# Gate tiles, first scores and exponentials put in another order in the layers of a one-core kernel

## Chip, cores and metric

One Trainium2 chip, one core. The metric is the device time of one execution in microseconds, as the median of several runs; lower is better. A profiled execution gives the trace from which all rows below are read.

## What is computed

The reference takes 256 tokens of 1024 features through two hybrid layers, then one mixer of another kind, then a mixture of 64 experts. All is float32. The change touches the two hybrid layers only. Cut to what matters, one such layer is:

```python
def hybrid_layer(x, norm_g, w_in, conv_w, conv_b, rg_wr, ..., w_out):
    h = rms_norm(x, norm_g)
    z = h @ w_in                      # rg_x, rg_gate, q, k_c, v_c, k_s, v_s, k_w, v_w, nsa_gate, br_gate
    y_a = rg_lru(causal_depthwise_conv(rg_x, conv_w, conv_b), rg_wr, rg_br, rg_wi, rg_bi, rg_lam)
    y_a = y_a * jax.nn.silu(rg_gate)
    y_b = nsa(q, k_c, v_c, k_s, v_s, k_w, v_w, br_gate, q_g, k_g, ...)
    y_b = y_b * jax.nn.silu(nsa_gate)
    return x + jnp.concatenate([y_a, y_b], axis=-1) @ w_out
```

`rg_lru` makes two gates r and i from the convolved features by block-diagonal products, a = exp(-8 r softplus(-lam)), u = sqrt(1 - a^2) * (i x), and scans h = a h + u over the tokens. `nsa` is attention with three branches: over compressed keys (15 blocks of 32 tokens, through a small two-layer network), over selected blocks and over a window. The results of the branches are weighted by gates and summed. With 256 tokens the selected and the window branch see all earlier tokens.

## The kernel before

The core's engines run in parallel, each in the order of its own queue, with counting semaphores between them. `layers_part` writes out, for each engine and each of the two layers, one fixed order of work; there is no planner. The eight PSUM banks are B[0] to B[7]. The activations lie with features on the partitions (`ht`, 8 chunks) and all 256 tokens in the free dimension; token-major results are made in two halves of 128 tokens (m = 0, 1).

The work around the change, with its line numbers:

- TensorE first makes q, the keys and values and the features of the recurrence (L542, L608), then transposes q and k (L618, L620). `compress(1, q)` (L592) is the rest of the first layer of the compression network for the values. `fold_compressed` (L599) adds its partial sums.
- `lru_gate(g, i)` (L624) makes the small block-diagonal gates of the recurrence from `cv`, the convolution that VectorE computes (L870, L872). ScalarE turns them into tanh in `gate` (L441), into `tr` for g = 0 and `ti` for g = 1. Both sets lie in B[2] and B[3], so the second waits until ScalarE has read the first (`tr_ready`).
- `score(n)` (L641), n = 0 to 3: scores of the pairs (branch, half) in `STEPS` = (0,0), (1,0), (0,1), (1,1). VectorE masks them and takes the row maximum (`mask(n)`, L883, L889, semaphore `masked`). ScalarE exponentiates (`exps(n)`, L449, eight activations). TensorE then turns the probabilities in twelve groups, `turn_p(k)` (L653), all through bank B[2], each waiting until ScalarE has copied the group before (`take_p(k)`, L456, `pt_ready`). `weigh(k)` (L663) multiplies group k with the values into B[3]. Groups 0 and 1 belong to n = 0, 2 and 3 to n = 1, 4 to 7 to n = 2, 8 to 11 to n = 3. The first `weigh` of a later n waits until VectorE has taken the sum before out of B[3] (`take`, L893 to L904, `o_taken`).
- `rg_gate(b)` on TensorE (L548) makes two tiles of 128 features of the large gate, eight products each with 256 tokens, into the two halves of B[0]. ScalarE's `rg_gate` (L460) makes the tanh, VectorE's `rg_gate` (L914) the product (`sgr_ready`); then B[0] is free for the next two tiles. `nsa_gate(m)` (L542, ScalarE L465, VectorE L919) uses B[0] in the same way afterwards.
- The compressed keys: the second compression layer on TensorE (L707) waits for `hid_ready` from VectorE (L923). VectorE normalizes and rotates the keys (L927 to L942) and copies the values into a block-diagonal matrix (`vbd`, L932), GpSimd makes the root (L372). TensorE transposes the keys (L718), ScalarE copies them (`kct`, L487), TensorE makes the compressed scores (L733).
- The recurrence: ScalarE makes `aa` = exp (L479), then `tr` = tanh (L491, `th_ready`), VectorE the squares (L946, L948, `uq_in`), ScalarE the square root (L495, with a load of its tables before it and one after it), VectorE the scan (L953 to L957) and `ya` (L973).
- `out_of_rg(m, h)` (L674): four products of `cv` with the output weights into B[4 + 2m + h]; `out_of_nsa` (L678) adds the other four.

SyncE issues the loads. Those for the next layer, or in the last layer for the mixer, wait for `comp1_made`, `rgg_done`, `nsag_done` and `out_done`. After the layers and the mixer it loads the experts' weights (L2128 and on) into the same buffers.

## Time and profile before

| | us |
|---|---|
| median of 3 runs | 1461.92 |
| lowest and highest | 1459.65, 1462.1 |
| the profiled execution | 1454.42 |
| its span in the trace | 1452.4 |

In the trace the two layers lie from the start to about 325 us, the mixer up to about 500 us, and the experts from there to the end. A span is the time from the first to the last instruction of the execution; the time of the execution has a little around it. Times in the rows below are microseconds from the start of the span. PE is TensorE, DVE VectorE, ACT ScalarE, POOL GpSimd and SP SyncE; a trailing q means the queue that issues. L542 is line 542 of the kernel. Matmul ends are modelled, and neighbouring groups overlap at their ends.

### The profile page before, as it was taken

Reading aid. Unit: us, or ns where it says so; the run is one execution under the profiler, and the core shown is the slowest. Engines: PE = TensorE matmul, PEld = TensorE weight load, DVE = VectorE, ACT = ScalarE, POOL = GpSimd, SP = SyncE. Lnnn points to the kernel's source line nnn. Section 1 sums busy time; section 2 is a strip of 40 time slices with the busy share of each in tenths; the row PEclk is TensorE's granted clock in tenths of the full one; section 3 lists DMA queues with packets and bytes.
Section 4 is the critical chain, followed back from the end, with each engine's and each line's share of the span. In section 5 each row is a group of like instructions: output and inputs, shape, how many; then the busy total and the mean of one; then the engine's idle time right before and its main releaser. Section 6 shows DMA issues by size and latency. Waiting matters only on the chain.

```text
span 1452.4 us, 35611 instructions
## 1 busy us (share of the span) xinstructions
PE 1081.7 (74%) x15890; PEld 776.2 (53%) x15890; DVE 344.1 (24%) x993; ACT 216.1 (15%) x598; POOL 68.3 (5%) x120
## 2 busy tenths in 40 slices
PE   7999999999999879865665665566566566656665
PEld 4785578545886658644443444444444444444443
DVE  2562256311663451111101110111011111111111
ACT  1172117200442011100000000000000000000000
POOL 1100010000112100000000000000000000000000
PEclk9999999999999899989888988888987888888898
DMA  9752245134110299999999999999999999999997
GB/s 287 266 169 71 90 150 199 30 116 132 58 60 4 81 429 417 426 430 431 429 431 430 430 431 430 431 430 430 430 430 430 430 430 430 430 430 430 431 429 312
DMA packets 69028, 463.39 MB, mean 319 GB/s; under 512 B 14789, under 2 KB 18278, under 8 KB 44390
## 3 DMA queue, kind: packets, MB, share of 16 engines
q1 hardware_dynamic: 64784, 459.77, 76.6%
q10 hardware_dynamic: 4182, 2.71, 0.7%
q8 instruction: 49, 0.80, 0.2%
q14 instruction: 13, 0.11, 0.0%
HBM read 461.41 MB, written 1.05 MB: 318 GB/s over the span
## 4 chain that ended last, share of the span: by engine, by line
DMA 54%; PE 8%; issue 1%; DVE 0%; ACT 0%; SPq 0%; POOLq 0%; DVEq 0%; POOL 0%
DMA weight_slots<-in_exp_w_down_dram 54%; PE bank L2377 4%; PE bank L2368 1%; PE bank L2360 1%; PE bank L2342 0%; PE bank L2328 0%; PE bank L2394 0%; ACT work_region L2298 0%; SPq L2212 0%; DVE normed_features L2499 0%; PE bank L2348 0%; DVE tokens L2577 0%; POOLq L2252 0%; DVE tokens L2562 0%; DVE tokens L2559 0%
## 5 line engine op out<-in xcount | busy, mean ns | idle before, releaser
L2368 PE MATMUL bank<-weight_slots,work_region 128*32 128x128 f32 x5120 | 180.2, 300 | 123.0 <-DMA weight_slots<-in_exp_w_up_dram 100.8
L2368 PEld LDWEIGHTS bank<-weight_slots,work_region 128*32 128x32 f32 x5120 | 155.2, 121 | 149.6 <-DMA weight_slots<-in_exp_w_up_dram 110.7
L2377 PE MATMUL bank<-weight_slots,work_region 128*32 128x256 f32 x1376 | 111.8, 479 | 87.8 <-DMA weight_slots<-in_exp_w_down_dram 87.8
L2368 PE MATMUL bank<-work_region 128*32 128x128 f32 x2560 | 92.3, 305 | 61.2 <-DMA work_region<-in_exp_w_up_dram 51.2
L2377 PEld LDWEIGHTS bank<-weight_slots,work_region 128*32 128x32 f32 x1376 | 58.2, 132 | 128.2 <-issue 87.7
L2368 PEld LDWEIGHTS bank<-work_region 128*32 128x32 f32 x2560 | 79.6, 123 | 74.5 <-DMA work_region<-in_exp_w_up_dram 56.3
L2298 ACT COPY work_region<-bank 128x256 f32<-128x256 f32 x64 | 23.8, 372 | 599.8 <-PE bank L2377 599.8
L2534 DVE TENSOR_SCALAR work_region<-work_region 128x128 f32<-128x128 f32 x128 | 38.5, 344 | 281.7 <-PE bank L2385 281.7
L542 PE MATMUL bank<-weight_slots,normed_features 128*128 128x512 f32 (+2 forms) x288 | 99.7, 503 | 1.9 <-DVE normed_features L813 1.9
L2377 PE MATMUL bank<-work_region 128*32 128x256 f32 x672 | 57.6, 496 | 47.4 <-DMA work_region<-in_exp_w_down_dram 44.9
L2545 DVE TENSOR_TENSOR work_region<-work_region,bank 128x128 f32<-128x128 f32 x64 | 23.9, 373 | 281.4 <-PE bank L2368 281.4
L2394 PE MATMUL bank<-work_region 32*128 32x256 f32 x1024 | 79.6, 425 | 6.2 <-issue 0.5
L542 PEld LDWEIGHTS bank<-weight_slots,normed_features 128*128 128x128 f32 x288 | 54.2, 190 | 41.7 <-issue 37.2
L2542 DVE SCALAR_TENSOR_TENSOR work_region<-work_region,bank 128x128 f32<-128x128 f32 x64 | 18.5, 289 | 228.9 <-ACT work_region L2284 228.9
L2377 PEld LDWEIGHTS bank<-work_region 128*32 128x32 f32 x672 | 29.0, 135 | 68.6 <-issue 50.2
L2394 PEld LDWEIGHTS bank<-work_region 32*128 32x128 f32 x1024 | 50.3, 202 | 26.3 <-ACT work_region L2298 22.7
L2253 POOL COPY work_region<-work_region 128x256 f32 x60 | 24.0, 400 | 829.9 <-PE bank L2368 779.8
L1413 PE MATMUL bank<-normed_features,weight_slots 128*128 128x256 f32 x224 | 49.4, 380 | 0.0
L2284 ACT ACTIVATE work_region<-bank 128x128 f32<-128x128 f32 x64 | 17.7, 277 | 210.6 <-PE bank L2368 210.6
L1413 PEld LDWEIGHTS bank<-normed_features,weight_slots 128*128 128x128 f32 x224 | 42.2, 190 | 5.6
L548 PE MATMUL bank<-normed_features,weight_slots 128*128 128x256 f32 x192 | 42.4, 379 | 0.0
L548 PEld LDWEIGHTS bank<-normed_features,weight_slots 128*128 128x128 f32 x192 | 36.1, 190 | 5.4 <-issue 0.8
(439 smaller groups left out, 1238.1 us busy)
## 6 DMA issues: line engine op xcount, KB each, us to landing
weight_slots<-in_exp_w_up_dram SPq DMA_DIRECT2D x43, 2048.0 KB, 41.0
weight_slots<-in_exp_w_down_dram SPq DMA_DIRECT2D x43, 2048.0 KB, 40.5
weight_slots<-in_exp_w_gate_dram SPq DMA_DIRECT2D x43, 2048.0 KB, 41.5
work_region<-in_exp_w_gate_dram SPq DMA_DIRECT2D x21, 2048.0 KB, 41.5
work_region<-in_exp_w_up_dram SPq DMA_DIRECT2D x21, 2048.0 KB, 40.8
work_region<-in_exp_w_down_dram SPq DMA_DIRECT2D x21, 2048.0 KB, 40.4
weight_slots<-in_w_in_dram SPq DMA_DIRECT2D x16, 2048.0 KB, 10.4
weight_slots<-in_w_out_dram SPq DMA_DIRECT2D x6, 2048.0 KB, 8.2
```

What stands on the lines that cost most here:

```text
L542: mm = nc.tensor.matmul(out, ht[:, c, m * P:(m + 1) * P], w[:, c, cols], start=c == 0, stop=c == KC - 1)
L548: mm = nc.tensor.matmul(out, w[:, c, cols], ht[:, c, :], start=c == 0, stop=c == KC - 1)
L1413: mm = nc.tensor.matmul(out, w[:, c, cols], ht[:, c, :], start=c == 0, stop=c == KC - 1)
L2253: nc.gpsimd.tensor_copy(xt[b], x_sorted[:, :, bass.ds(at, BLK)]).then_inc(Q["xt_ready"], 1)
L2284: nc.scalar.activation(th, B[4][:, 0:P], ACT.Tanh, scale=0.5).then_inc(Q["gate_tanh"], 1)
L2298: nc.scalar.copy(y, B[7][:, 0:256]).then_inc(Q["y_ready"], 1)
L2368: mm = nc.tensor.matmul(B[bank][BLK * j:BLK * (j + 1), 0:P], x[:, c], w[u][:, c, j * P:(j + 1) * P], start=c == 0, stop=c == KC - 1, tile_ ...
L2377: mm = nc.tensor.matmul(B[7][BLK * j:BLK * (j + 1), 0:256], hidt[u][:, BLK * k:BLK * (k + 1)], w_down[u][:, k, j * 256:(j + 1) * 256], sta ...
L2394: mm = nc.tensor.matmul(B[j][:, m * 256:(m + 1) * 256], sgt[u][r, m], y[r], start=False, stop=True, skip_group_check=True, tile_position=( ...
L2534: ins = V.tensor_scalar(sel_gate[:, m], const("slot_of"), p, g, ALU.is_equal, ALU.mult)
L2542: V.scalar_tensor_tensor(th, th, 1.0, B[4][:, 0:P], ALU.add, ALU.mult).then_inc(Q["hid_half"], 1)
L2545: V.tensor_tensor(by_row(hid), in_order(th), in_order(B[5][:, 0:P]), ALU.mult).then_inc(Q["hid_ready"], 1)
```

## The change

It changes the written order in `layers_part`, on three engines, and adds no work.

- TensorE: `compress(1, ...)` goes ahead of `score(0)`, and `score(1)` follows at once, ahead of the small gates. `rg_gate(b)` is split into `rg_tile(i)`: tile 0 goes behind the fold, ahead of the second set of small gates, tile 1 behind that set and ahead of `turn_p(0)`, tile 2 behind `score(2)` (which itself moves ahead of `turn_p(2)`) and ahead of `turn_p(2)`, tile 3 behind `turn_p(3)`. The second compression goes behind `turn_p(0)`. The transpose of the compressed keys goes behind `weigh(1)`. Half of `out_of_rg(0, 0)`, with its waits, goes ahead of `turn_p(7)`.
- ScalarE: `rg_gate(0)` goes ahead of `aa`, `take_p(1)` ahead of `exps(1)`, `take_p(2)` ahead of the copies of the compressed keys.
- VectorE: `rg_gate(0)` goes between the copies into `vbd` and the rest of the key chain.

```diff
--- before.py
+++ after.py
@@ -473,19 +473,19 @@
                 nc.scalar.activation(tc, compressed_hidden, ACT.Tanh, scale=0.5).then_inc(S["comp1_tanh"], 1)
                 gate(1, ti, S["ti_ready"])
                 take_p(0)
+                rg_gate(0)
                 act.wait_ge(S["c_ready"], 2)
                 act.wait_ge(S["tr_ready"], was("tr_ready") + CT)
                 for i in range(CT):
                     nc.scalar.activation(aa[:, i], tr[:, i], ACT.Exp, bias=lam[:, 11, i:i + 1], scale=lam[:, 11, i:i + 1])\
                         .then_inc(S["aa_ready"], 1)
+                take_p(1)
                 exps(1)
-                rg_gate(0)
-                take_p(1)
+                take_p(2)
                 act.wait_ge(S["kc_transposed"], was("kc_transposed") + 1)
                 for g in range(NG):
                     r = slice(64 * g, 64 * g + 64)
                     nc.scalar.copy(kct[r, g, 0:NB], B[1][r, 256:256 + NB]).then_inc(S["kct_ready"], 1)
-                take_p(2)
                 act.wait_ge(S["aa_ready"], was("aa_ready") + CT)
                 for i in range(CT):
                     nc.scalar.activation(tr[:, i], tr[:, i], ACT.Tanh, bias=lam[:, 10, i:i + 1], scale=lam[:, 10, i:i + 1])\
@@ -625,10 +625,10 @@
                     if i % 2:
                         mm.then_inc(S["lru_gates_done"], 1)
 
-                def rg_gate(b):
-                    for i in (2 * b, 2 * b + 1):
-                        mm = features(B[0][:, i % 2 * T:(i % 2 + 1) * T], chunk(RGG_S, 512), slice(i * P, (i + 1) * P))
-                    mm.then_inc(S["rgg_done"], 1)
+                def rg_tile(i):
+                    mm = features(B[0][:, i % 2 * T:(i % 2 + 1) * T], chunk(RGG_S, 512), slice(i * P, (i + 1) * P))
+                    if i % 2:
+                        mm.then_inc(S["rgg_done"], 1)
 
                 def nsa_gate(m):
                     tokens(m, B[0][:, :], chunk(NSAG_S, 512), slice(0, 512)).then_inc(S["nsag_done"], 1)
@@ -669,8 +669,8 @@
                         mm = nc.tensor.matmul(B[1][:, g * 256:(g + 1) * 256], pct[:, m, g], vbd[:, g], start=True, stop=True)
                     mm.then_inc(S["cmp_out"], 1)
 
-                def out_of_rg(m, h):
-                    for k in range(CT):
+                def out_of_rg(m, h, some=range(CT)):
+                    for k in some:
                         nc.tensor.matmul(B[4 + 2 * m + h][:, :], cv[:, k, m * P:(m + 1) * P], w_out_c[h][:, k, :], start=k == 0, stop=False)
 
                 def out_of_nsa(m, h):
@@ -685,45 +685,47 @@
                                                 yb[:, m, 2 * k:2 * k + 2].rearrange("p h d -> p (h d)"), ident)
                     t.then_inc(S["yb_transposed"], 1)
 
-                pe.wait_ge(S["qkt_ready"], was("qkt_ready") + 2)
-                score(0)
                 pe.wait_ge(mem["w1_loaded"][1], weights)
                 for q in range(4):
                     mm = compress(1, q)
                 mm.then_inc(S["comp1_made"], 1)
+                pe.wait_ge(S["qkt_ready"], was("qkt_ready") + 2)
+                score(0)
+                pe.wait_ge(S["qkt_ready"], was("qkt_ready") + 4)
+                score(1)
                 pe.wait_ge(mem["small_in"], weights * 9)
                 pe.wait_ge(S["cv_ready"], was("cv_ready") + CT)
                 for i in range(CT):
                     lru_gate(0, i)
                 fold_compressed()
-                pe.wait_ge(S["qkt_ready"], was("qkt_ready") + 4)
-                score(1)
+                pe.wait_ge(loaded[RGG_S], weights)
+                rg_tile(0)
                 pe.wait_ge(S["tr_ready"], was("tr_ready") + CT)
                 for i in range(CT):
                     lru_gate(1, i)
+                rg_tile(1)
+                pe.wait_ge(S["ti_ready"], was("ti_ready") + CT)
+                turn_p(0)
                 pe.wait_ge(S["hid_ready"], was("hid_ready") + 1)
                 for v in range(2):
                     for g in range(NG):
                         mm = nc.tensor.matmul(B[1][0:NB, (v * NG + g) * HD:(v * NG + g + 1) * HD], hc[:, v, g * NB:(g + 1) * NB], w2[:, v],
                                               start=True, stop=True)
                 mm.then_inc(S["comp2_done"], 1)
-                pe.wait_ge(S["ti_ready"], was("ti_ready") + CT)
-                turn_p(0)
-                pe.wait_ge(loaded[RGG_S], weights)
-                rg_gate(0)
                 turn_p(1)
                 weigh(0)
+                pe.wait_ge(S["masked"], was("masked") + 2)
+                score(2)
+                pe.wait_ge(S["sgr_ready"], was("sgr_ready") + 1)
+                rg_tile(2)
+                turn_p(2)
+                weigh(1)
                 pe.wait_ge(S["kc_ready"], was("kc_ready") + 1)
                 pe.wait_ge(S["vbd_ready"], was("vbd_ready") + 1)
                 nc.tensor.transpose(B[1][:, 256:256 + NB], kc[0:NB].rearrange("p g d -> p (g d)"), ident[0:NB, 0:NB])\
                     .then_inc(S["kc_transposed"], 1)
-                turn_p(2)
-                weigh(1)
-                pe.wait_ge(S["masked"], was("masked") + 2)
-                score(2)
                 turn_p(3)
-                pe.wait_ge(S["sgr_ready"], was("sgr_ready") + 1)
-                rg_gate(1)
+                rg_tile(3)
                 weigh(2)
                 weigh(3)
                 pe.wait_ge(S["kct_ready"], was("kct_ready") + NG)
@@ -747,6 +749,11 @@
                     for g in range(NG):
                         t = nc.tensor.transpose(B[1][:, (1 - m) * 256 + g * P:(1 - m) * 256 + (g + 1) * P], pc[:, m, g], ident)
                     t.then_inc(S["pc_transposed"], 1)
+                pe.wait_ge(S["masked"], was("masked") + 4)
+                pe.wait_ge(S["ya_ready"], was("ya_ready") + CT)
+                for h in range(2):
+                    pe.wait_ge(loaded[WO_S[h]], second)
+                out_of_rg(0, 0, range(0, 2))
                 turn_p(7)
                 weigh(6)
                 pe.wait_ge(S["sgn_ready"], was("sgn_ready") + 1)
@@ -755,11 +762,7 @@
                 pe.wait_ge(S["pct_ready"], was("pct_ready") + 2)
                 compressed_out(0)
                 turn_p(8)
-                pe.wait_ge(S["masked"], was("masked") + 4)
-                pe.wait_ge(S["ya_ready"], was("ya_ready") + CT)
-                for h in range(2):
-                    pe.wait_ge(loaded[WO_S[h]], second)
-                out_of_rg(0, 0)
+                out_of_rg(0, 0, range(2, CT))
                 turn_p(9)
                 weigh(8)
                 pe.wait_ge(S["o_taken"], was("o_taken") + 3)
@@ -932,6 +935,7 @@
                         ins = V.tensor_scalar(vbd[32 * j:32 * j + NB, g, j * HD:(j + 1) * HD],
                                               B[1][0:NB, (NG + g) * HD:(NG + g + 1) * HD], 0.5, None, ALU.mult)
                 ins.then_inc(S["vbd_ready"], 1)
+                rg_gate(0)
                 dve.wait_ge(S["kc_rstd"], was("kc_rstd") + 1)
                 after(V.tensor_tensor(kn, kn, shape(rsk[0:NB].unsqueeze(2), NB, NG, HD), ALU.mult))
                 after(V.tensor_tensor(kn, kn, shape(gain_c[0:NB].unsqueeze(1), NB, NG, HD), ALU.mult))
@@ -940,7 +944,6 @@
                 V.tensor_tensor(kbn[:, :, 0:8], kn[:, :, 8:16], es[:, :, 0:8], ALU.mult)
                 after(V.tensor_tensor(kbn[:, :, 8:16], kn[:, :, 0:8], es[:, :, 8:16], ALU.mult))
                 V.tensor_tensor(kn[:, :, 0:ROPE], kan[:, :, 0:ROPE], kbn, ALU.add).then_inc(S["kc_ready"], 1)
-                rg_gate(0)
                 xt = xc[:, :, CONV_W - 1:]
                 dve.wait_ge(S["aa_ready"], was("aa_ready") + CT)
                 after(V.tensor_tensor(xt, aa, aa, ALU.mult))
```

## Rows read from the trace of the kernel before

**Rows 1.** The page, part 4: chain that ended last, share of span.

```profile
DMA 54%; PE 8%; issue 1%; DVE 0%; ACT 0%; SPq 0%; POOLq 0%; DVEq 0%; POOL 0%
```

**Rows 2.** SyncE's issue queue: start, us, queue, line, operation, transfer, count.

```profile
33.40 9.14 SPq L275 DMA_DIRECT2D weight_slots<-in_w_in_dram  x2
...
500.08 0.34 SPq L2128 DMA_DIRECT2D weight_slots<-in_exp_w_up_dram  x1
```

**Rows 3.** Windows: length, busy of PE, PEld, DVE, ACT, POOL, clock, DMA share, GB/s.

```profile
80.00:118.00 38.00, 36.58 (x216) 29.27 (x216) 24.53 (x81) 25.47 (x75) 0.88 (x2) 1.00 0.28 91
```

**Rows 4.** Timeline of TensorE, layer 0: start, us, line, operation, count, [idle before <-releaser].

```profile
67.06 1.16 PE L641 MATMUL bank<-work_region 64*128 64x128 f32 x16 [0.29 <-ACT work_region L434]
68.15 1.08 PE L592 MATMUL bank<-weight_slots,work_region 128*30 128x128 f32 x32
71.19 1.97 PE L624 MATMUL bank<-work_region 128*128 128x256 f32 x8 [1.96 <-DVE work_region L872]
72.99 0.53 PE L599 MATMUL bank<-const_rows,work_region 128*128 128x32 f32 x4
73.44 1.16 PE L641 MATMUL bank<-work_region 64*128 64x128 f32 x16
...
77.50 0.62 PE L707 MATMUL bank<-work_region 128*15 128x64 f32 x8 [0.97 <-DVE work_region L923]
```

**Rows 5.** Timeline of TensorE, later in layer 0, and one row of layer 1.

```profile
115.91 0.63 PE L653 MATMUL bank<-const_rows,normed_tokens 128*128 128x128 f32 x4 [1.42 <-ACT work_region L456]
...
126.33 3.60 PE L674 MATMUL bank<-weight_slots,work_region 128*128 128x512 f32 x8
...
130.21 1.00 PE L663 MATMUL bank<-work_region 128*128 128x64 f32 x8
...
219.22 1.97 PE L624 MATMUL bank<-work_region 128*128 128x256 f32 x8 [1.96 <-DVE work_region L872]
```

**Rows 6.** Timeline of TensorE, middle of layer 0.

```profile
87.46 0.23 PE L718 MATMUL bank<-const_rows,work_region 15*128 15x15 f32 x1
...
88.11 1.00 PE L663 MATMUL bank<-work_region 128*128 128x64 f32 x8
89.04 2.00 PE L641 MATMUL bank<-work_region 64*128 64x256 f32 x16
90.97 0.66 PE L653 MATMUL bank<-const_rows,work_region 128*128 128x128 f32 x4
91.46 7.07 PE L548 MATMUL bank<-normed_features,weight_slots 128*128 128x256 f32 x32
98.37 1.90 PE L663 MATMUL bank<-work_region 128*128 128x64 f32 x16
```

**Rows 7.** Timeline of ScalarE, layer 0.

```profile
79.38 0.58 ACT L456 COPY work_region<-bank 128x512 f32<-128x512 f32 x1 [0.75 <-PE bank L653]
...
84.53 0.39 ACT L449 ACTIVATE work_region<-work_region 128x128 f32<-128x128 f32 x1
...
87.73 0.35 ACT L487 COPY work_region<-bank 64x15 f32<-64x15 f32 x2 [0.36 <-PE bank L718]
...
88.79 2.07 ACT L491 ACTIVATE work_region<-work_region 128x256 f32<-128x256 f32 x4
```

**Rows 8.** Timeline of VectorE, layer 0.

```profile
79.25 0.27 DVE L927 TENSOR_SCALAR work_region<-bank 15x128 f32<-15x128 f32 x1
...
80.07 1.80 DVE L932 TENSOR_SCALAR work_region<-bank 15x64 f32<-15x64 f32 x8
...
90.97 1.23 DVE L948 SCALAR_TENSOR_TENSOR work_region<-work_region 128x1024 f32<-128x1024 f32 x1 [2.23 <-ACT work_region L491]
...
95.49 0.69 DVE L899 TENSOR_TENSOR work_region<-bank,work_region 128x512 f32<-128x512 f32 x1
...
129.03 0.69 DVE L899 TENSOR_TENSOR work_region<-bank,work_region 128x512 f32<-128x512 f32 x1
```

**Rows 9.** Windows, a stretch of the mixer; columns as in rows 3.

```profile
480.00:484.00 4.00, 4.00 (x68) 3.77 (x67) 0.85 (x2) 0.37 (x1) 0.00 (x0) 0.50 0.00 0
```

## The prediction

> **What bounds the kernel now.** I read the chain of work that ended last first. Weight transfers of the experts hold 54% of it [rows 1], and SyncE issues the first of them at 500.08 us, when the work in front of the experts lets go of its buffers [rows 2]. Nothing before that moment waits for this stream. So the layers stand wholly ahead of a stage of fixed length: a microsecond won or lost in a layer is a microsecond at the end, and there are two layers.
>
> Within a layer I asked which engine has waits. In the stretch from 80 to 118 us TensorE is busy 36.58 of 38 us at a granted clock of 1.00, VectorE 24.53 and ScalarE 25.47 [rows 3]. TensorE is therefore the bound, and its idle places are the prize. Its timeline shows them in layer 0: 0.29 us ahead of the first score, 1.96 us ahead of the products of the convolution, 0.97 us ahead of the second compression and 1.42 us ahead of a turned group [rows 4, 5]. Layer 1 has the same wait of 1.96 us, 148.03 us later [rows 5]. Most of the rest of the layer, TensorE has a product to run while ScalarE and VectorE work through their own long chain. That cover is what this change redistributes.
>
> **The change, part by part.** All times are those of layer 0 in the trace. For TensorE I count from the start of one group to the start of the next, since groups overlap at their ends.
>
> *Compression and both scores ahead of the convolution.* A score costs 1.09 us (67.06 to 68.15), the compression about 1.08 [rows 4]. Three in a row from 66.8 end near 70.0. But the first product needs VectorE's convolution, which none of this moves, so it still starts at 71.19 [rows 4]. The wait of 1.96 shrinks to some 1.2 to 1.5 us; the second score no longer stands behind it. That is a gain of about 1.1 us of TensorE's later order, counted below.
>
> *Gate tiles between the small gates and the first turned group.* Two tiles took 6.91 us (91.46 to 98.37), so one is 3.46 [rows 6]. Four small gates are 1.80 (71.19 to 72.99) and the fold 0.45 (72.99 to 73.44) [rows 4]. The new order gives 71.19 + 1.80 + 0.45 + 3.46 + 1.80 + 3.46 = 82.16 for the start of the first turned group. ScalarE's second set of gates starts behind the first two small gates, about 78, takes no more than the 2.07 of four other activations of this size [rows 7], and is hidden by the second tile. The weights of the tile are now wanted at 73.4. Their transfer is in the pair whose issue begins at 33.40, 40 us earlier [rows 2], so I take nothing for this wait; the bounds are 0 and, if it landed only when the second compression ran before, 4.1 us in layer 0 alone (77.50 against 73.4) [rows 4].
>
> *From the first turned group to the third.* The group's last transpose ends 0.66 us after its start [rows 6], at 82.8. The second compression (0.62 us [rows 4]) runs meanwhile. ScalarE's copy takes 0.58 [rows 7], so the next group starts near 83.5, with a wait of about 0.5 us on TensorE. Then come a turned group of 0.45, a weighing of 0.93 (88.11 to 89.04) and the third score of 1.93 (89.04 to 90.97) [rows 6]: TensorE stands at 86.8. Here it meets an added wait, `sgr_ready`, in front of tile 2. Behind it are queued turned groups 2 and 3 and the transpose of the compressed keys. The path to it: second compression ends at 83.2, VectorE's key statistics and eight copies take 2.62 (79.25 to 80.07 + 1.80 = 81.87) [rows 8], its gate product 0.69, as another 128x512 product does [rows 8]; 86.6. It is met with 0.2 us to spare, so I cost it at nothing; without that cover each further delay of VectorE counts fully. Tile 2 then ends at 90.26.
>
> *The exponentials later on ScalarE.* After the copy at 83.4 ScalarE has the gate's tanh (0.58, as a copy of its size), four decays (2.07, as four of that size [rows 7]), a copy (0.58) and eight exponentials of 0.39 (one is shown in [rows 7]; 3.1 in all): it is through at 89.7 or a little sooner. TensorE wants them at 90.26. Hidden by tile 2, with some 0.6 us of slack.
>
> *What is late next: the tanh of the decays.* In the new order ScalarE must first copy the turned compressed keys. TensorE reaches their transpose after a turned group (0.45) and a weighing (0.93), so near 91.65; its 0.23 us end at 91.88 [rows 6]. ScalarE's copies began 0.04 us after that end in the trace (87.73 [rows 7] against 87.46 + 0.23 [rows 6]) and take about 0.3, so the tanh starts at 92.2, not at 88.79 [rows 7]. This is the shift that decides: 3.4 us. The bounds: without the 0.5 us wait above 2.9; with another 0.4 of signal delays and missed slack 3.8.
>
> *Where the 3.4 us go.* From the tanh a chain without slack runs through VectorE (square root's input at 90.97, mask, first weighted sum, which ends at 95.49 + 0.69 = 96.18 [rows 8]), ScalarE's square root, the third set of exponentials, VectorE's scan and compressed scores, the fourth mask, the fourth set of exponentials, the tanh of the first NSA gate and the copy on which TensorE waited before at 115.91 [rows 5]. All of it moves by 3.4. In the kernel before, it ran behind two gate tiles (91.46 to 98.37 [rows 6]). Now one tile is left there. TensorE ends it at 92.3 + 3.46 = 95.8 and then has nothing until the weighted sum leaves its bank at 96.18 + 3.4 = 99.6: a new wait of 3.8 us, and the weighing starts 1.2 us later than at 98.37 [rows 6]. Everything saved before is lost here.
>
> *Half of the output product moved ahead.* The group of eight takes 3.60 us [rows 5], half of it 1.8. Moved in front of the turned group at 115.91 it fills part of a wait, but does not shorten it: the group waits for ScalarE, now until 115.91 + 3.4 = 119.3. Later TensorE has 1.8 us less to do ahead of the weighing that was at 130.21 [rows 5]. That weighing also needs VectorE's bank, free at 129.03 + 0.69 = 129.72 [rows 8]; only 130.21 - 129.72 = 0.49 less a signal, say 0.45, is given back, and a wait of about 1.3 us stands where the half was. So the half-product is also cover taken from a place that needed it.
>
> *The queues.* SyncE's waits on the compression and on the last gate tile are satisfied a little earlier, that on the second NSA gate 3 us later; the loads behind them are for the next layer's or the mixer's stages and I take nothing for them. GpSimd's root for the compressed keys moves with the second compression and runs beside VectorE's copies.
>
> *The sum.* 3.4 - 0.45 = 2.95 us per layer, 5.9 for two. The profiled execution took 1454.42 us (span 1452.4), so it would take 1460.3. The median of the runs shown stands 7.5 above that execution, for reasons no row tells; I add the difference to the median: 1461.92 + 5.9 = 1467.8. By the bounds of the shift, 2.45 to 3.35 a layer, 1466.8 to 1468.6.
>
> **The rivals.**
>
> *Faster: TensorE's own order sets the end.* The change fills waits of 0.29, 0.97, 1.42 and about half of 1.96 [rows 4, 5], less the new 0.5: some 3.1 us a layer, 6.2 in all, which gives 1455.7. It needs the tanh to start early enough that the weighing behind tile 3 finds its bank free at 95.8, that is by 92.2 - 3.8 = 88.4; the kernel breaks even when the shift is 0.45, with a tanh at 89.2. For it speaks that the tiles go to real waits. Against it: two and a half gate tiles now stand ahead of the transpose on which the tanh waits, and their 3.46 us each are measured. Chance 0.10.
>
> *No difference: the shift is half as long.* Within 0.2% (2.9 us, about what a measurement of this kernel can tell from no change) it needs a net loss under 1.45 us a layer, a tanh before 90.7. This would be so if ScalarE could reach the tanh without the transposed keys, or if the small groups overlap with the tiles more than start-to-start distances show. Time 1463.4 with a shift of 1.2. Chance 0.14.
>
> *Slower still: the clock falls in the new wait.* In the trace TensorE's granted clock is at its upper level of 2.4 GHz through the layers, waits of 1.4 to 2 us included [rows 3, 5]. Later, after sparse small products, it is at 0.50, the level of 1.2 GHz, for whole stretches [rows 9]. The new wait of 3.8 us is longer than any in the layers. Four microseconds at 0.50 do two of work, so one such stretch behind each new wait costs 2 us a layer: 1467.8 + 4 = 1471.8. It decides when the granted clock behind tile 3 reads below 1.00. The Trainium skill's page "TensorE: Matmul & The Clock Gate", section "HAM oscillation — how this bites in real kernels", states that waits between groups of matmuls can drop the clock again and again, so that each group begins at half rate; it speaks against a change that gathers idle time in one place. The layers' rows do not show it. Chance 0.12.
>
> **How the numbers follow.** The forecast has 0.64, the slower rival 0.12, no difference 0.14, faster 0.10. So faster by over 0.2% 0.10, within 0.2% 0.14, slower 0.76. The range starts from 1466.8 to 1468.6, takes in the spread of the runs (1459.65 to 1462.1) and the clock rival above, and a part of the half shift below: 1463.5 to 1472.5.
>
> **What would show it.** Right, if the trace after has the first turned group near 82.2, the tanh of the decays near 92, TensorE waiting some 3.8 us for VectorE's bank behind tile 3, about 1.5 us for ScalarE at 119, and about 1.3 us for VectorE ahead of the weighing at 133, in both layers, and the experts' first issue near 506. Wrong, if tile 3 is followed by the weighing without a wait, if the tanh comes before 90.7, or if `sgr_ready` or the tile's weights hold TensorE ahead of tile 0 or 2, which would make it slower than forecast.

## The result: 0.7% slower

The changed kernel takes 1471.03 us in the median of five runs (1467.86 to 1474.97), against 1459.94 for the kernel before, measured beside it (1458.71 to 1462.1). The ratio is 1.0070, with a 95% interval of 1.0050 to 1.0089, so about 10 us more (the two medians lie 11.09 us apart). The forecast was 5.9 us more, 1467.8 against a median before of 1461.92; the measured time lies in its range.

The profiled execution of the changed kernel took 1474.97 us, with this span (first line of the page):

```profile
span 1473.0 us, 35611 instructions
```

The first issue for the experts on SyncE's queue comes at 516.90, where it came at 500.08 [rows 2]:

```profile
516.90 0.34 SPq L2131 DMA_DIRECT2D weight_slots<-in_exp_w_up_dram  x1
```

Now TensorE's timeline, layer 0, with one row of layer 1 at the end. Columns are start, us, line, operation, count and, in brackets, the idle time before and its releaser. This execution reaches the first gate product 1.30 us later than the profile before (72.49 against 71.19), which is its start and not the change; I subtract it in all comparisons.

```profile
72.49 1.97 PE L624 MATMUL bank<-work_region 128*128 128x256 f32 x8 [1.43 <-DVE work_region L875]
...
83.38 0.60 PE L653 MATMUL bank<-const_rows,normed_tokens 128*128 128x128 f32 x4
...
88.07 3.72 PE L548 MATMUL bank<-normed_features,weight_slots 128*128 128x256 f32 x16
...
93.65 3.62 PE L548 MATMUL bank<-normed_features,weight_slots 128*128 128x256 f32 x16
101.09 2.56 PE L663 MATMUL bank<-work_region 128*128 128x64 f32 x16 [3.83 <-DVE work_region L902]
103.44 3.57 PE L735 MATMUL bank<-work_region 128*128 128x32 f32 x16
...
107.85 3.79 PE L641 MATMUL bank<-work_region 64*128 64x256 f32 x16
...
123.73 0.60 PE L653 MATMUL bank<-const_rows,normed_tokens 128*128 128x128 f32 x4
...
137.56 1.10 PE L663 MATMUL bank<-work_region 128*128 128x64 f32 x8 [1.12 <-DVE work_region L902]
...
226.67 1.97 PE L624 MATMUL bank<-work_region 128*128 128x256 f32 x8 [1.43 <-DVE work_region L875]
```

From 72.49 to 226.67 a layer takes 154.18 us; it was 148.03 [rows 4, 5]. That is 6.15 us a layer, 12.3 for two. The rest of the 20.6 us between the two spans is the 1.30 of the start, 3.8 of an experts' stage that was longer (from the first issue to the end 956.1 against 952.3) and the remaining 3.2 of the mixer. The change does not touch the mixer's or the experts' stage, and another execution of the changed kernel, shown below, has both within 2 us of the kernel before.

Three waits stand where the prediction put them, or near. Ahead of the first gate product 1.43 us are left of 1.96 [rows 4]. The weighing behind tile 3 waits 3.83 us for VectorE's sum (L902), and the weighing at 137.56 waits 1.12 us. But the rows behind 101.09 show a second thing: two weighings take 2.56 us instead of 1.90 [rows 6], the compressed scores (L735) 3.57, the eight pairs of scores (L641) 3.79 instead of 2.00 [rows 6]. These groups are the same work. The granted clock says why. These are windows of the same trace: length, busy time of PE, PEld, DVE, ACT, POOL, clock, DMA share, GB/s.

```profile
98.00:101.00 3.00, 0.00 (x0) 0.00 (x0) 2.90 (x16) 2.94 (x6) 0.00 (x0) 1.00 0.74 228
101.00:102.00 1.00, 0.91 (x8) 0.91 (x9) 0.97 (x2) 1.00 (x6) 0.00 (x0) 1.00 1.03 403
104.00:112.00 8.00, 8.00 (x37) 6.50 (x37) 7.66 (x21) 1.76 (x5) 0.00 (x0) 0.50 0.08 29
```

```profile
256.00:266.00 10.00, 10.00 (x48) 8.77 (x47) 9.59 (x22) 3.93 (x14) 0.00 (x0) 0.50 0.29 108
```

In the first window TensorE has nothing to do and the clock stays at 1.00. About a microsecond after work has come back it falls to 0.50, the lower of its two levels (1.2 GHz), and stays there till about 112.6 although TensorE is busy without a gap. Layer 1 repeats it from 256 to 266. In the kernel before, the clock stood at 1.00 over the same work [rows 3].

ScalarE and VectorE, layer 0, show the chain that ends in that wait: the copies of the compressed keys, the tanh of the decays (L491) behind them, and at the end VectorE's sum (L902).

```profile
93.26 0.36 ACT L488 COPY work_region<-bank 64x15 f32<-64x15 f32 x2 [0.42 <-PE bank L725]
93.64 2.08 ACT L491 ACTIVATE work_region<-work_region 128x256 f32<-128x256 f32 x4
```

```profile
100.35 0.69 DVE L902 TENSOR_TENSOR work_region<-bank,work_region 128x512 f32<-128x512 f32 x1
```

The tanh starts at 93.64, so at 92.34 on the clock of the trace before, against 88.79 [rows 7]: 3.55 us later. The sum ends at 101.04, 99.74 on that clock, against 96.18 [rows 8]: 3.56 later. The shift passes through unchanged.

### The profile page after: what moved, and what is told of

Same layout as the page of the kernel before. It is cut to its first block, busy times and chain, and to the rows that moved or that the text cites. A ratio compares the mean times of both kernels' runs of the same rounds, so it can differ in the third digit from the quotient of the medians.

```text
span 1473.0 us, 35611 instructions
## 1 busy us (share of the span) xinstructions
PE 1100.4 (75%) x15890; PEld 786.2 (53%) x15890; DVE 344.2 (23%) x993; ACT 217.3 (15%) x598; POOL 68.3 (5%) x120
## 4 chain that ended last, share of the span: by engine, by line
DMA 52%; PE 9%; issue 1%; DVE 1%; ACT 0%; SPq 0%; POOLq 0%; DVEq 0%; POOL 0%
DMA weight_slots<-in_exp_w_down_dram 52%; PE bank L2380 5%; PE bank L2371 2%; PE bank L2363 1%; PE bank L2397 1%; PE bank L2345 0%; ACT work_region L2301 0%; SPq L2215 0%; DVE normed_features L2502 0%; PE bank L2351 0%; DVE tokens L2580 0%; POOLq L2255 0%; DVE normed_features L2479 0%; DVE tokens L2562 0%; DVE tokens L2565 0%
## 5 line engine op out<-in xcount | busy, mean ns | idle before, releaser
L2380 PE MATMUL bank<-weight_slots,work_region 128*32 128x256 f32 x1376 | 117.6, 499 | 90.4 <-DMA weight_slots<-in_exp_w_down_dram 90.3
L542 PE MATMUL bank<-weight_slots,normed_features 128*128 128x512 f32 (+2 forms) x288 | 101.3, 509 | 1.7 <-DVE normed_features L816 1.7
L542 PEld LDWEIGHTS bank<-weight_slots,normed_features 128*128 128x128 f32 x288 | 54.8, 192 | 42.4 <-issue 37.9
```

Of the source, the lines that this page charges most:

```text
L542: mm = nc.tensor.matmul(out, ht[:, c, m * P:(m + 1) * P], w[:, c, cols], start=c == 0, stop=c == KC - 1)
L2380: mm = nc.tensor.matmul(B[7][BLK * j:BLK * (j + 1), 0:256], hidt[u][:, BLK * k:BLK * (k + 1)], w_down[u][:, k, j * 256:(j + 1) * 256], sta ...
```

## The experiments

The theory after the result has two parts. First, the new order starts the tanh of the decays too late, and takes away one of the two gate tiles that covered the chain behind it; this costs some 3 us a layer. Second, the wait that this leaves brings the clock down, and the slow stretch costs some 3 us more. The rivals: the loss is the late chain alone, with the low clock hidden under waits; or it lies in the gate tiles in front or the exponentials. For all runs I also give the time from the first gate product of layer 0 to that of layer 1, which is free of the start and of the later stages.

### Keep TensorE busy in the wait

```diff
                 turn_p(3)
+                features(B[0][:, T:2 * T], chunk(RGG_S, 512), slice(3 * P, 4 * P))
                 rg_tile(3)
```

> The changed kernel with gate tile 3 computed twice, so that eight redundant products (3.46 us) run where TensorE waited 3.83 us for VectorE's bank. Theory (the clock falls because of that wait, and the slow stretch behind it costs about 3 us a layer on top of the later chain): the wait shrinks to about 0.4 us, the granted clock stays at 1.00 through the layers, the chain of ScalarE and VectorE is not moved, each layer is some 3 us shorter than in the changed kernel, 1464 to 1466 us in all. Rival (the loss is the later chain alone, the low clock hides under waits): the time stays at 1470 to 1471, or rises where the added products stand in the way.

Measured: 1464.45 us in the median, 1.0022 of the kernel before (1.0005 to 1.0038). The changed kernel stood at 1.0070, so by the two ratios eight more products a layer make it some 7 us faster. TensorE's timeline, and two windows with the columns as above:

```profile
71.11 1.97 PE L624 MATMUL bank<-work_region 128*128 128x256 f32 x8 [1.42 <-DVE work_region L876]
...
99.72 2.00 PE L663 MATMUL bank<-work_region 128*128 128x64 f32 x16 [0.38 <-DVE work_region L903]
...
119.39 0.63 PE L653 MATMUL bank<-const_rows,normed_tokens 128*128 128x128 f32 x4 [1.45 <-ACT work_region L456]
...
133.24 1.10 PE L663 MATMUL bank<-work_region 128*128 128x64 f32 x8 [1.11 <-DVE work_region L903]
...
222.35 1.97 PE L624 MATMUL bank<-work_region 128*128 128x256 f32 x8 [1.42 <-DVE work_region L876]
```

```profile
100.00:116.00 16.00, 15.99 (x96) 11.25 (x96) 13.74 (x42) 6.61 (x24) 0.00 (x0) 1.00 0.37 132
251.00:267.00 16.00, 15.99 (x94) 11.24 (x95) 13.97 (x42) 6.61 (x24) 0.00 (x0) 1.00 0.38 132
```

The wait for the same sum is 0.38 us, the clock is 1.00 in both layers, and two weighings take 2.00 us. A layer takes 151.24 us, which is 2.94 less than the changed kernel and 3.21 more than the kernel before. The weighing starts as long after the first gate product as in the changed kernel (28.61 and 28.60 us), so the added products delay nothing. So the 6.15 us of a layer split into 3.21 for the order and 2.94 for the clock. The wait of 1.45 us at 119.39, which the prediction expected and the changed kernel did not show, is there again: at the lower clock TensorE itself had come too late for it (123.73 without a wait). That is the larger part of why some 10 us at half clock cost only 2.94: from the weighing to the next large group (L542) TensorE takes 12.28 us in the changed kernel and 7.69 here, and the wait takes up 1.45 of these 4.59.

### The tanh of the decays first

```diff
                         .then_inc(S["aa_ready"], 1)
+                act.wait_ge(S["aa_ready"], was("aa_ready") + CT)
+                for i in range(CT):
+                    nc.scalar.activation(tr[:, i], tr[:, i], ACT.Tanh, ...).then_inc(S["th_ready"], 1)
                 take_p(1)
                 exps(1)
                 take_p(2)
...
-                act.wait_ge(S["aa_ready"], was("aa_ready") + CT)
-                for i in range(CT):
-                    nc.scalar.activation(tr[:, i], tr[:, i], ACT.Tanh, ...).then_inc(S["th_ready"], 1)
                 take_p(3)
```

> The changed kernel with ScalarE's tanh of the decays directly behind the decays, ahead of the third copy and the second exponentials. Theory (the start of this tanh sets the chain that ends at the weighing behind tile 3): the wait of 3.83 us goes, replaced by about 0.9 us ahead of turned group 2 and 1.5 us ahead of turned group 4; the clock stays at 1.00; about 1461 to 1463 us. Rival (the gate tiles in front, or the exponentials' place, cost the time whatever the tanh does): 1468 to 1471.

Measured: 1464.44 us, 1.0027 of the kernel before (1.0014 to 1.0040), a little above what was expected. TensorE's timeline and the tanh on ScalarE:

```profile
72.94 1.97 PE L624 MATMUL bank<-work_region 128*128 128x256 f32 x8 [1.44 <-DVE work_region L875]
...
93.22 0.66 PE L653 MATMUL bank<-const_rows,work_region 128*128 128x128 f32 x4 [1.00 <-ACT work_region L449]
...
103.87 0.83 PE L653 MATMUL bank<-const_rows,normed_tokens 128*128 128x128 f32 x4 [1.46 <-ACT normed_tokens L449]
...
222.65 1.97 PE L624 MATMUL bank<-work_region 128*128 128x256 f32 x8 [1.43 <-DVE work_region L875]
```

```profile
87.53 2.08 ACT L484 ACTIVATE work_region<-work_region 128x256 f32<-128x256 f32 x4
```

The tanh starts at 87.53 and the weighing behind tile 3 has no wait any more. The two waits that were expected, for the second exponentials and the third, are 1.00 and 1.46 us. A layer takes 149.71 us, 1.68 more than before. That the clock would stay at 1.00 was a miss. It fell for some 3 us in both layers (in layer 1 from 254.4), though no wait is longer than 1.5 us, and this may be why the time lies above the expected one:

```profile
104.00:107.00 3.00, 3.00 (x16) 2.25 (x18) 2.46 (x6) 0.89 (x2) 0.00 (x0) 0.54 0.77 287
```

So the tanh's place sets the wait behind tile 3. With the gate tiles in front where the change put them, a layer is 1.53 us shorter than at full clock with the late tanh (151.24), in spite of the short low stretch. How the remaining 1.68 split between the two new waits and that stretch was not measured.

### Tile 2 back beside tile 3

```diff
-                pe.wait_ge(S["sgr_ready"], was("sgr_ready") + 1)
-                rg_tile(2)
                 turn_p(2)
...
                 turn_p(3)
+                pe.wait_ge(S["sgr_ready"], was("sgr_ready") + 1)
+                rg_tile(2)
                 rg_tile(3)
```

> The changed kernel with gate tile 2 moved back beside tile 3, behind turned group 3. Theory (cover taken away): TensorE waits some 2.6 us for the exponentials ahead of turned group 2, but two tiles again cover the chain, the tanh starts about 1 us sooner, the wait behind the tiles falls to about 0.5 us; the clock stays up; a layer is still about 2 us longer than before, 1463 to 1465 us. Rival (tile 2's place does not matter): 1470 to 1471.

Measured: 1464.91 us, 1.0025 of the kernel before (1.0013 to 1.0037). TensorE's timeline:

```profile
73.07 1.97 PE L624 MATMUL bank<-work_region 128*128 128x256 f32 x8 [1.43 <-DVE work_region L875]
...
91.23 0.66 PE L653 MATMUL bank<-const_rows,work_region 128*128 128x128 f32 x4 [2.52 <-ACT work_region L449]
...
100.75 2.00 PE L663 MATMUL bank<-work_region 128*128 128x64 f32 x16 [0.37 <-DVE work_region L902]
...
223.38 1.97 PE L624 MATMUL bank<-work_region 128*128 128x256 f32 x8 [1.43 <-DVE work_region L875]
```

The idle time moves to another place, 2.52 us ahead of turned group 2, and the wait behind the tiles falls to 0.37. Layer 0 takes 150.31 us, 2.28 more than before and 0.93 less than at full clock with tile 2 forward (151.24). Counted from the first gate product, the tanh starts 0.91 us sooner than in the changed kernel, which fits these 0.93. So tile 2's own place is worth about 0.9 us of the order's cost, and most of it stays.

That the clock would stay up was a miss here as well. It fell in both layers, for some 3 us in layer 0 and some 7 us in layer 1, though the wait of 2.52 us lies more than 12 us earlier and the wait directly ahead is 0.37. Windows of this run, columns as above:

```profile
104.00:108.00 4.00, 4.00 (x23) 3.27 (x24) 3.86 (x8) 0.81 (x2) 0.00 (x0) 0.57 0.95 364
256.00:260.00 4.00, 4.00 (x18) 2.80 (x18) 3.69 (x11) 0.89 (x2) 0.00 (x0) 0.50 0.54 198
```

### The front part alone

In the kernel before, only the compression and both first scores go ahead of the convolution's products:

```diff
-                pe.wait_ge(S["qkt_ready"], was("qkt_ready") + 2)
-                score(0)
                 pe.wait_ge(mem["w1_loaded"][1], weights)
                 for q in range(4):
                     mm = compress(1, q)
                 mm.then_inc(S["comp1_made"], 1)
+                pe.wait_ge(S["qkt_ready"], was("qkt_ready") + 2)
+                score(0)
+                pe.wait_ge(S["qkt_ready"], was("qkt_ready") + 4)
+                score(1)
...
                 fold_compressed()
-                pe.wait_ge(S["qkt_ready"], was("qkt_ready") + 4)
-                score(1)
```

> The kernel before with only the first part of the change: compression, then both first scores, ahead of the convolution's products. Theory (the products wait for VectorE either way, and the next wait is for ScalarE's first exponentials): the wait ahead of the products falls from 1.96 to about 1.4 us, the wait ahead of the second compression grows by as much as was saved, and the time is that of the kernel before within 0.1%. Rival (filling a TensorE wait is worth its length): 1.1 us a layer, about 2 us faster.

Measured: 1460.99 us, 0.9994 of the kernel before (0.9981 to 1.0007): no difference. TensorE's timeline:

```profile
72.85 1.97 PE L624 MATMUL bank<-work_region 128*128 128x256 f32 x8 [1.44 <-DVE work_region L872]
...
79.17 0.62 PE L707 MATMUL bank<-work_region 128*15 128x64 f32 x8 [1.43 <-DVE work_region L923]
...
220.91 1.97 PE L624 MATMUL bank<-work_region 128*128 128x256 f32 x8 [1.42 <-DVE work_region L872]
```

The wait ahead of the second compression grows from 0.97 [rows 4] to 1.43 us, and a layer takes 148.06 us. The first product still waits for the convolution, and the second compression for VectorE's L923, whose input ScalarE makes behind its exponentials: it starts 6.32 us after the first product, where it was 6.31. A wait that ends on another engine's time can be filled, but the time comes back only if what stands behind it can also start sooner.

This profile also shows the low clock in layer 0, without any long wait ahead of it. In layer 1 it does not fall, and there too the layer is as long as before: from its first gate product to the mixer's first product 106.10 us against 106.08. So the low stretch does not hide a gain.

```profile
104.00:108.00 4.00, 4.00 (x22) 2.88 (x22) 3.76 (x11) 1.19 (x3) 0.00 (x0) 0.63 0.90 343
```

### Half of the output product alone, and without it

In the kernel before, only the half moves ahead of turned group 7:

```diff
+                pe.wait_ge(S["masked"], was("masked") + 4)
+                pe.wait_ge(S["ya_ready"], was("ya_ready") + CT)
...
+                out_of_rg(0, 0, range(0, 2))
                 turn_p(7)
...
                 turn_p(8)
-                pe.wait_ge(S["masked"], was("masked") + 4)
-                pe.wait_ge(S["ya_ready"], was("ya_ready") + CT)
...
-                out_of_rg(0, 0)
+                out_of_rg(0, 0, range(2, CT))
```

> The kernel before with only half of the output product moved ahead of turned group 7. Theory: it fills the wait of 1.42 us there, a wait of about 1.2 us appears ahead of the weighing that needs VectorE's bank, a layer takes 147.7 us against 148.03. Rival (filling the wait is worth its length): 146.6 us a layer.

A single execution, 1460.02 us beside runs of the kernel before from 1454.07 to 1464.84, which says nothing; the trace does. TensorE's timeline:

```profile
73.18 1.97 PE L624 MATMUL bank<-work_region 128*128 128x256 f32 x8 [1.96 <-DVE work_region L873]
...
131.87 1.10 PE L663 MATMUL bank<-work_region 128*128 128x64 f32 x8 [1.12 <-DVE work_region L900]
...
220.98 1.97 PE L624 MATMUL bank<-work_region 128*128 128x256 f32 x8 [1.95 <-DVE work_region L873]
```

The wait of 1.42 us [rows 5] is gone, one of 1.12 us stands ahead of the later weighing, and a layer takes 147.80 us, 0.23 less than before. The half is worth 0.2 us and not its 1.8.

The opposite, on the kernel with tile 3 twice: the output product again in one piece.

```diff
-                out_of_rg(0, 0, range(0, 2))
                 turn_p(7)
...
-                out_of_rg(0, 0, range(2, CT))
+                out_of_rg(0, 0)
```

> The changed kernel with tile 3 computed twice, as in the run before with that, and the output product of four again in one piece behind turned group 8. Theory (the half moved ahead stands in a wait for ScalarE, and takes cover from the weighing behind it): the wait ahead of turned group 7 grows from 1.45 to about 3.2 us, the wait of 1.11 us ahead of the weighing at the end goes, a layer takes about 151.7 us against 151.24. Rival (a moved half is worth its 1.72 us): 153 us a layer.

A single execution, 1460.34 us. The wait is 3.17 us, as expected, and the weighing's wait is gone. But the clock fell behind this wait, and in layer 1 elsewhere, so the length of layer 0 (153.23 us) is not that of the order alone. TensorE's timeline, with three rows of layer 1, and a window of layer 0:

```profile
121.29 1.03 PE L653 MATMUL bank<-const_rows,normed_tokens 128*128 128x128 f32 x4 [3.17 <-ACT work_region L456]
...
226.25 1.97 PE L624 MATMUL bank<-work_region 128*128 128x256 f32 x8 [1.42 <-DVE work_region L875]
...
274.52 0.63 PE L653 MATMUL bank<-const_rows,normed_tokens 128*128 128x128 f32 x4 [0.21 <-ACT work_region L456]
...
335.87 0.22 PE L1405 MATMUL bank<-const_rows,mixer_param_rows 34*128 34x34 f32 x1 [1.10 <-PEq L1015]
```

```profile
121.00:125.00 4.00, 3.71 (x14) 3.15 (x15) 0.40 (x1) 1.27 (x4) 0.00 (x0) 0.57 0.01 4
```

Layer 1 gives the size. Its low stretch, 258 to 265 us, lies ahead of turned group 7, which still waits 0.21 us for ScalarE and starts 48.27 us after the first gate product, as with the half moved ahead (48.27 in layer 1 there). From then on the clock is at 1.00. From its first gate product to the mixer's first product layer 1 takes 109.62 us, with the half moved ahead 109.28 (222.35 to 331.63). So the half is worth 0.34 us here and not 1.72, near the 0.23 in the kernel before.

This low stretch also limits what filling does. Up to turned group 7 the run has the order of the first experiment, and the wait behind tile 3 is filled (0.38 us are left in both layers). Yet in layer 1 the clock fell for some 7 us. So it stayed up behind the filled wait in three of four layers; behind the wait of 3.83 us it fell in all, for some 10 us.

### Both kernels once more

> The changed kernel once more, for its profile. Theory (the wait of 3.83 us behind tile 3 brings the clock down each time): the granted clock is at 0.50 for some 10 us behind the wait in both layers again, a layer takes about 154 us. Rival (the low clock in the first profile was chance): full clock in at least one layer, which then takes about 151.2 us.

Measured: 1467.55 us. TensorE's timeline and two windows:

```profile
99.96 2.52 PE L663 MATMUL bank<-work_region 128*128 128x64 f32 x16 [3.83 <-DVE work_region L902]
...
254.14 3.04 PE L663 MATMUL bank<-work_region 128*128 128x64 f32 x16 [3.83 <-DVE work_region L902]
```

```profile
102.00:110.00 8.00, 8.00 (x39) 6.89 (x38) 7.62 (x19) 2.62 (x8) 0.00 (x0) 0.50 0.19 70
256.00:264.00 8.00, 8.00 (x38) 7.24 (x39) 7.62 (x18) 2.80 (x10) 0.00 (x0) 0.50 0.21 78
```

The same wait to the hundredth and the low clock behind it, in both layers; a layer takes 154.19 us. Both profiles of the changed kernel, four layers in all, have it. Its mixer and experts' stage are as long as in the kernel before to within 2 us, so the longer stages of the first profile were chance.

> The kernel before once more, for its profile. Theory (without a wait of this length the clock mostly stays up, but the narrow products of the weighings and compressed scores can bring it down for a few us, as in the run with the front part alone): 148.03 us a layer, or up to 1.5 us more where a short low stretch stands near 104 us. Rival (the low stretch belongs to the changed order only): 148.0 in both layers at a clock of 1.00.

Measured: 1456.93 us, a layer 148.04 us, the clock at 1.00 in both layers. That fits the rival named in the expectation as well as the theory; that the clock can fall at these groups without a long wait ahead is shown by the front part alone, not here.

### A version from the findings

The front part and the moved half stay. Gate tile 0 goes behind the second set of small gates, tile 1 behind the second compression, tiles 2 and 3 around turned group 3. On ScalarE the tanh of the decays comes before copy 2 and the square root before copy 3.

Against the changed kernel, on TensorE:

```diff
                 fold_compressed()
-                pe.wait_ge(loaded[RGG_S], weights)
-                rg_tile(0)
...
                     lru_gate(1, i)
-                rg_tile(1)
+                pe.wait_ge(loaded[RGG_S], weights)
+                rg_tile(0)
                 pe.wait_ge(S["ti_ready"], was("ti_ready") + CT)
                 turn_p(0)
...
                 mm.then_inc(S["comp2_done"], 1)
+                rg_tile(1)
                 turn_p(1)
                 weigh(0)
+                pe.wait_ge(S["kc_ready"], was("kc_ready") + 1)
+                pe.wait_ge(S["vbd_ready"], was("vbd_ready") + 1)
+                nc.tensor.transpose(B[1][:, 256:256 + NB], ...).then_inc(S["kc_transposed"], 1)
                 pe.wait_ge(S["masked"], was("masked") + 2)
                 score(2)
-                pe.wait_ge(S["sgr_ready"], was("sgr_ready") + 1)
-                rg_tile(2)
                 turn_p(2)
                 weigh(1)
-                pe.wait_ge(S["kc_ready"], was("kc_ready") + 1)
-                pe.wait_ge(S["vbd_ready"], was("vbd_ready") + 1)
-                nc.tensor.transpose(B[1][:, 256:256 + NB], ...).then_inc(S["kc_transposed"], 1)
+                pe.wait_ge(S["sgr_ready"], was("sgr_ready") + 1)
+                rg_tile(2)
                 turn_p(3)
                 rg_tile(3)
```

ScalarE's order between copy 0 and the third exponentials is now: decays, second exponentials, copy 1, gate's tanh, compressed keys, tanh of the decays, copy 2, square root, copy 3. VectorE makes the gate's product behind the key chain, as in the kernel before.

> A version made from the findings: compression and both scores ahead of the convolution's products and half of the output product ahead of turned group 7, as in the change; but gate tile 0 behind the second set of small gates, tile 1 behind the second compression, turned group 1, first weighing, key transpose and third score behind it, then turned group 2, weighing, tile 2, turned group 3, tile 3; on ScalarE the second exponentials directly behind the decays, then copy 1, the gate's tanh, the keys, the tanh of the decays, copy 2, the square root, copy 3. Theory (the start of the tanh of the decays and the square root set the chain): the tanh starts near 87 instead of 88.8, the chain is 1.5 to 2 us earlier, no wait of TensorE over 1.6 us in the middle of a layer, a layer takes some 146 us against 148.03, 1456 to 1458 us in all. Rival (TensorE's own order, or the clock behind narrow products, holds the time): 148 us a layer, the time of the kernel before.

Measured: 1455.38 us in the median, 0.9971 of the kernel before (0.9953 to 0.9988). By its interval it is faster than the kernel before; it was not run beside the changed one, whose ratio was 1.0070. TensorE's timeline, the tanh on ScalarE, and a window of layer 0:

```profile
72.99 1.96 PE L624 MATMUL bank<-work_region 128*128 128x256 f32 x8 [1.42 <-DVE work_region L875]
...
129.82 1.10 PE L663 MATMUL bank<-work_region 128*128 128x64 f32 x8 [1.12 <-DVE work_region L902]
...
218.94 1.97 PE L624 MATMUL bank<-work_region 128*128 128x256 f32 x8 [1.43 <-DVE work_region L875]
```

```profile
88.67 2.08 ACT L490 ACTIVATE work_region<-work_region 128x256 f32<-128x256 f32 x4
```

```profile
80.00:130.00 50.00, 48.75 (x266) 35.37 (x264) 30.44 (x103) 28.21 (x81) 0.88 (x2) 1.00 0.34 109
```

A layer takes 145.95 us, 2.08 less than before. With the first product at 72.99 the tanh at 88.67 is 1.92 us earlier than before relative to it, and the copy on which turned group 7 waited is no longer a wait. The only wait between 80 and 130 us is the 1.12 us of the moved half, and the clock is 1.00. What each of the moves gives was not measured, but for the two taken from the change: the front part nothing and the half 0.23 us.

## Why the prediction was right, and where not

The sign, the place and most sizes held. On the clock of the trace before, the first turned group came at 82.08 (said 82.16), tile 2 at 86.77 (86.8), the tanh at 92.34 (92.2), the wait behind tile 3 was 3.83 us (3.8), the weighing at 99.79 (99.6), the wait ahead of the last weighing 1.12 us (1.3). `sgr_ready` did not hold tile 2, and the exponentials were hidden behind it. The gate's weights had landed.

That the time lies in the range is in part luck. The chain of waits accounts for 3.21 of the 6.15 us that a layer became longer; the rest is the clock, which the forecast had put at nothing. The range reached far enough because it took in the rival's 1471.8, and the measured 1471.03 lies nearer to that than to the forecast of 1467.8. The median of the kernel before also came out 2 us lower than the 1461.92 from which the forecast started, which hides part of the miss.

**The order's own cost.** The sum said 2.95 us a layer. The kernel with tile 3 computed twice, which has the changed order at full clock, shows 3.21. Turned group 7 is 3.56 us later there (119.39 less 71.11, against 115.91 less 71.19) where 3.4 stood. The later weighing is 3.11 us later (133.24 against 130.21, in the same way), so 0.45 is given back, as said. In the medians that run shows less than in its trace: a ratio of 1.0022 is some 3 us (by the interval at most 5.5) where two layers make 6.4. Why is open.

**The step that failed** is the choice between forecast and the rival "the clock falls in the new wait". It had a chance of 0.12 and came true in all four profiled layers of the changed kernel. The reason given against it, that the layers' rows showed full clock across waits of 1.4 to 2 us, was no evidence for a wait twice as long, and it did not look at what runs behind the wait: weighings and scores, at which the clock also fell in runs without such a wait. The trace of the kernel before even held a case. In the mixer, ahead of [rows 9], TensorE was idle for 1.74 us (up to 474.33) amid small products, and the clock went to 0.50 between 476 and 478. Its price was too small as well. It took four microseconds at 0.50 and so 2 us a layer, and no run shows a stretch of that length behind this wait; the low stretch lasts some 10 us and costs 2.94. With that price the forecast would have been 11.8 us for two layers, where the profile shows 12.3 and the medians about 10. The Trainium skill's page "TensorE: Matmul & The Clock Gate", section "HAM oscillation — how this bites in real kernels", says that waits between groups of matmuls can drop the clock again and again, so that each group begins at half rate. The traces agree that the granted clock goes to 0.50 behind each wait of 3.83 us; they differ in that it does so 0.7 to 1.3 us after the group has begun.

**The fill of the first wait**, which the prediction calls a gain of about 1.1 us of TensorE's order, rightly adds nothing to its sum: the front part alone is worth nothing (0.9994). Booked as a gain it would have been 1.1 us a layer.

Two expected signs were not there in the changed kernel. The wait of 1.5 us at 119 was eaten by the low clock, and is back at 1.45 us when the clock is held up. The experts' first issue was expected near 506 and came at 516.9; at full clock (506.21 in that run's trace) it is near.

What stays open is why the clock also falls for some 3 to 7 us behind short waits or none, in some layers and not in others.

## What to carry to other kernels

Before moving cover into a wait, ask what the work behind the wait waits for next, and what the cover was hiding where it stood. Here two gate tiles of 3.46 us each hid a chain of ScalarE and VectorE. With tiles moved forward, about 2 us of waits were filled, the chain began later, and with one tile left over it a wait of 3.83 us stood. And on TensorE a gathered wait has a second price: filling it, even with redundant products, was worth 2.94 us in the layer measured. Cutting the idle time into shorter waits was not enough to keep the clock up throughout: with the tanh first, and with tile 2 back, it still fell for some 3 to 7 us.

## What the runs showed of the hardware

In the changed kernel the clock did not fall during the wait of 3.83 us but 0.7 to 1.3 us after work had resumed, and it stayed down for some 10 us of unbroken work: weighings, compressed scores, scores. With the wait filled, the same groups ran at 1.00 in three layers of four. At these groups the clock also fell in other runs without such a wait ahead: for some 3 us in one layer with the front part alone, for some 3 us in both layers with the tanh first, behind waits of 1.00 and 1.46 us; for some 3 and 7 us with tile 2 back, and for some 7 us in layer 1 of the run with tile 3 twice and the output product in one piece, where the wait directly ahead is 0.37 or 0.38. It stayed at 1.00 in the four layers of the two profiles of the kernel before, and in both layers of the first run with tile 3 twice, with the half alone and in the last version. In another place, behind the wait of 3.17 us ahead of turned group 7, it fell for some 3 us. What decides between these is not shown. The two profiled executions of the kernel before (1454.42 and 1456.93) are among its fastest, of 1454 to 1465 us; whether the clock falls in its slower ones no run here shows.
